# LayerNorm of mixer D: the sums over channels from one added row on VectorE instead of four chunks on TensorE

### What is the reference?

```python
def _layernorm(x, g, b):
    xf = x.astype(jnp.float32)
    mu = jnp.mean(xf, axis=-1, keepdims=True)      # over the 512 channels
    xc = xf - mu
    y = xc * lax.rsqrt(jnp.mean(xc * xc, axis=-1, keepdims=True) + EPS)
    return (y * g.astype(jnp.float32) + b.astype(jnp.float32)).astype(x.dtype)
...
    yc = _pool_mix(p_ext, pos0, pr['pool_w'][li], pr['pool_scale'][li])
    gl = ga * jax.nn.sigmoid(gg)
    gl_ext = jnp.concatenate([st_d.astype(gl.dtype), gl], axis=1)
    dc = _dwconv(gl_ext, pr['conv_d_w'][li]) + pr['conv_d_b'][li]
    yd = jax.nn.silu(_layernorm(dc, pr['d_ln_g'][li], pr['d_ln_b'][li]))
```

### What was edited?

The four chunks are added up on DVE, by three additions of 128 x 1032, and TensorE multiplies the resulting row with the ones in three products of 344 columns in place of twelve. This is done for the values (into the third area of `S`) and for the squares (in place, in `ln_row(1)`). The additions for the values stand on DVE ahead of the memset that releases `gap_zero`; those for the squares stand between the pooling work of chunk 1 and its evacuation.

```diff
             def ln_sums(which):
 
                 pe.wait_ge(evac[1], evacuated(Q0["C"] + 1 + 2 * which) - 1)
-                for ch in range(KW):
-                    if which == 1:
-                        pe.wait_ge(ln_sq, ch + 1)
-                    elif ch == 0:
-                        pe.wait_ge(ln_in, 1)
-                    for a in range(NT):
-                        rhs = dc[:, ch, a * TT:(a + 1) * TT] if which == 0 else ln_row(ch + 1)[:, a * TT:(a + 1) * TT]
-                        mmi = pe.matmul(ps[:, 3 + a, 0:TT], ones, rhs, start=(ch == 0), stop=(ch == KW - 1))
-                    mmi.then_inc(ln_prod, 1)
+                pe.wait_ge(ln_in, 1 + which)
+                for a in range(NT):
+                    mmi = pe.matmul(ps[:, 3 + a, 0:TT], ones, (ln_row(1) if which else sbf(2))[:, a * TT:(a + 1) * TT],
+                                    start=True, stop=True)
+                mmi.then_inc(ln_prod, 1)
...
             dve.wait_ge(stored, 16 * 5)
-            dve.engine_nop().then_inc(ln_in, 1)
+            link(tt(sbf(2), dc[:, 0, :], dc[:, 1, :], ADD))
+            link(tt(sbf(2), sbf(2), dc[:, 2, :], ADD))
+            tt(sbf(2), sbf(2), dc[:, 3, :], ADD).then_inc(ln_in, 1)
 
             dve.memset(sbf(0, 0, PC), 0.0).then_inc(gap_zero, 1)
-            dve.wait_ge(ln_prod, KW)
+            dve.wait_ge(ln_prod, 1)
             ts(three(ln_row(0)), pset(1), 1.0 / W, None, MUL).then_inc(evac[1], 1)
...
+                if ch == 1:
+                    for j in range(1, KW):
+                        dve.wait_ge(ln_sq, j + 1)
+                        added = tt(ln_row(1), ln_row(1), ln_row(j + 1), ADD)
+                        if j < KW - 1:
+                            link(added)
+                        else:
+                            added.then_inc(ln_in, 1)
                 dve.wait_ge(pool_prod, ch + 1)
...
                 if ch == 1:
-                    dve.wait_ge(ln_prod, 2 * KW)
+                    dve.wait_ge(ln_prod, 2)
                     ts(three(ln_row(1)), pset(1), 1.0 / W, EPS, MUL, ADD).then_inc(evac[1], 1)
```

### What does the profiler show before the change?

One profiled execution on the slowest core, in us unless ns is written; L12 is line 12 of the kernel. 1 busy time (PEld: TensorE's weight loads), 2 busy tenths in 40 slices (PEclk: granted clock), 3 DMA queues, 4 the chain that ended last, 5 costly groups with the idle time before them and its releaser, 6 DMA issues.

```text
span 1712.2 us, 21763 instructions
## 1 busy us (share of the span) xinstructions
PE 1603.7 (94%) x8142; PEld 1280.2 (75%) x8142; DVE 733.5 (43%) x989; ACT 379.4 (22%) x480; POOL 298.9 (17%) x197
## 2 busy tenths in 40 slices
PE   4799999999999999989999999995899999999967
PEld 2559999999999999878999997884444444444423
DVE  4631035776344788663223425777111111111127
ACT  3752112222101111213223223332111111111102
POOL 2011212222122222112322221000111011101021
PEclk9899999999999999999999999996899999999978
DMA  9571112231111222112232225331999999999945
GB/s 402 203 272 45 49 56 62 61 86 57 49 49 44 79 76 71 56 31 62 61 91 62 84 71 161 124 111 62 390 424 384 370 366 364 367 373 368 358 151 231
DMA packets 54086, 290.40 MB, mean 170 GB/s; under 512 B 6792, under 2 KB 6792, under 8 KB 38544
## 3 DMA queue, kind: packets, MB, share of 16 engines
q1 hardware_dynamic: 40592, 241.06, 39.4%
q0 software_dynamic: 7984, 28.91, 4.3%
q10 hardware_dynamic: 5472, 19.93, 2.8%
HBM read 239.80 MB, written 50.79 MB: 170 GB/s over the span
## 4 chain that ended last, share of the span: by engine, by line
PE 82%; DVE 6%; issue 3%; ACT 3%; DMA 3%; POOL 2%; SPq 1%; DVEq 0%; ACTq 0%; POOLq 0%
PE ps L664 45%; PE ps L869 15%; PE ps L880 8%; PE ps L745 5%; PE ps L650 2%; POOL w_lo L1191 2%; PE ps L854 2%; DMA h_f_area<-w_mod 1%; PE ps L916 1%; ACT S L1013 1%; PE ps L609 1%; ACT w_hi L958 1%; DMA xg<-h_scratch,idx 1%; PE ps L717 1%; PE ps L768 1%
## 5 line engine op out<-in xcount | busy, mean ns | idle before, releaser
L1191 POOL TENSOR_TENSOR w_lo<-raw,w_hi 128x1024 fp32r<-128x1024 f32 x92 | 223.5, 2429 | 758.8 <-ACT w_hi L958 687.5
L664 PE MATMUL ps<-h_hi,w_hi 128*128 128x344 f32 x1440 | 307.5, 322 | 14.4 <-POOL w_lo L1191 7.9
L664 PE MATMUL ps<-h_lo,w_hi 128*128 128x344 f32 x1440 | 305.6, 320 | 0.0
L664 PE MATMUL ps<-h_hi,w_lo 128*128 128x344 f32 x1440 | 304.0, 319 | 0.0
L869 PE MATMUL ps<-we,xgT 128*128 128x512 f32 x608 | 267.7, 593 | 0.0
L664 PEld LDWEIGHTS ps<-h_hi,w_hi 128*128 128x128 f32 x1440 | 240.7, 188 | 21.2 <-issue 19.8
L664 PEld LDWEIGHTS ps<-h_lo,w_hi 128*128 128x128 f32 x1440 | 243.5, 189 | 0.0
L664 PEld LDWEIGHTS ps<-h_hi,w_lo 128*128 128x128 f32 x1440 | 239.9, 188 | 0.0
L869 PEld LDWEIGHTS ps<-we,xgT 128*128 128x128 f32 x608 | 112.9, 191 | 127.5 <-issue 127.5
L1366 DVE SCALAR_TENSOR_TENSOR G<-G,sm 128x1024 f32<-128x1024 f32 x120 | 183.9, 1533 | 19.7 <-DVE G L1366 17.7
L958 ACT ACTIVATE w_hi<-raw 128x1024 fp32r<-128x1024 f32 x92 | 97.0, 1055 | 208.3 <-PE ps L664 208.3
(11 more groups left out here) (258 smaller groups left out, 1637.5 us busy)
## 6 DMA issues: line engine op xcount, KB each, us to landing
we<-w_exp SPq DMA_DIRECT2D x38, 2048.0 KB, 13.3
we<-w_exp SPq DMA_DIRECT2D x38, 1024.0 KB, 7.4
raw<-w_gate SPq DMA_DIRECT2D x32, 768.0 KB, 5.3
y_scratch<-yb ACTq DMA_DIRECT2D x38, 512.0 KB, 12.3
y_scratch<-zeros SPq DMA_DIRECT2D x64, 256.0 KB, 5.3
raw<-w_mix SPq DMA_DIRECT2D x14, 1024.0 KB, 4.8
h_f_area<-w_mod SPq DMA_DIRECT2D x8, 1024.0 KB, 23.0
m<-w_mod SPq DMA_DIRECT2D x8, 1024.0 KB, 8.7
```

The source lines that it names most:

```text
L664: mmi = pe.matmul(ps[:, 3 * s + a, 0:TT], w[:, s, k, :], rr[:, k, a, :], start=(k == 0 and x == 0), stop=(k == nk - 1 and x == 2))
L1191: pool.tensor_tensor(w_lo[:, s, :, :].rearrange("p k n -> p (k n)"), raw[:, s, :], w_hi[:, s, :, :].rearrange("p k n -> p (k n)").bitcast( ...
```

### How long did it take before?

| | us |
|---|---|
| median of 3 runs | 1715.69 |
| lowest, highest | 1715.05, 1717.78 |
| the profiled execution's own time | 1714.0 |
| span of the profiled execution | 1712.2 |
| PE busy (share of the span) | 1603.7 (94%) |
| PE weight loads busy | 1280.2 (75%) |
| DVE busy | 733.5 (43%) |
| ACT busy | 379.4 (22%) |
| POOL busy | 298.9 (17%) |

### What happened to the run time?

The edit hardly moved the run time (-0.31%).

| | before | after |
|---|---|---|
| median, us | 1717.53 (10 runs) | 1711.34 (10 runs) |
| lowest, highest, us | 1714.95, 1717.96 | 1710.22, 1714.69 |
| ratio, 95% interval | | 0.9969 [0.9960, 0.9979] |
| span of the profiled execution, us | 1712.2 | 1709.4 |
| PE busy, us | 1603.7 | 1597.6 |

The ratio is the time after by the time before. By it the change wins 5.3 us (1717.53 x 0.0031), between 3.6 and 6.9 us; the two medians differ by 6.2 us.

The account below looks back on a forecast made before the run. The prediction took TensorE, going group to group of mixer C with each sum and its DVE evacuation in order, as the bound. Gains of 2.2 + 4.0 = 6.2 us took 1715.69 to 1709.5 us, range 1707 to 1712.5.

Parts of the forecast that it names:

- The first sum: Sum of the values behind group 0 of mixer C: 5.2 us of products go, TensorE waits 3.0 more, 2.2 won.
- The second sum: Sum of the squares: additions (3.8 us) fit DVE's 5.38 us idle before the pooling product's evacuation; 4.0 us won.
- split of y: Ahead of the second sum's evacuation: DVE splits until 737.5 us, so only 4.03 us of idle time are won.
- Behind this the chain only shifts: From the second sum to the end: the 6.2 us carry through unchanged, 1715.69 to 1709.5 us.
- The way to the other side: First sum's new 3 us wait halves TensorE's clock for one group: 11.4 us more, 1721 us; slower by over 0.2%: 0.03.

### Why was the prediction right, and which step held less well?

The cause of the gain, 6.26 us in the trace and 5.3 us in the times (by the ratio; 6.2 us by the medians), is shown: each sum sends six records (2.0 us) through TensorE in place of 24 (7.1 to 7.2 us), on the path that ends last, and part of the time so freed is given up again to waits for DVE.

**The first sum: 2.2 us forecast, 2.14 us measured.** The prediction said that 5.2 us of products go and that TensorE waits 3.0 us more, as three additions of 1.26 us now stand between the last tap and the product. The six records took 1.97 us in place of 7.10, and they started 3.95 us behind the last tap in place of 0.96, 3.0 us later (2.76 us of it show as TensorE's idle time). So group 1 of mixer C started 7.34 us behind the last tap in place of 9.48. With the values alone changed the times do not show it, 0.9994 [0.9985, 1.0003] of the time before; in its trace group 1 came 1.7 us earlier, and 2.1 us without what a fall of TensorE's clock took there. That the additions lie on the path was tried with three more of them in front, which moved the start of the sum's products by 3.8 us. The Trainium skill, "VectorE: DVE Perf Modes", section on the TRN2 errata, gives an fp32 addition of two tensors as (N + 151)/0.96 ns. An estimate by that for N = 1032 is 1.232 us, and the trace agrees, with 1.23 us.

**The second sum: 4.0 us forecast, 4.12 us measured.** The prediction put the additions of the squares into a wait of DVE of 5.38 us. They took 3.76 us and left 1.69 us of it. The prediction bounded the gain by DVE's split of y: the evacuation started at 735.76 us, right behind the split, with the products done at 734.63. With the squares alone changed group 3 came 4.10 us earlier and the kernel took 0.9978 [0.9969, 0.9987] of the time before, 3.8 us.

**What bounds the second gain is broader than the prediction said.** It named the split of y ahead of the evacuation of the second sum. With the evacuation moved ahead of half the split, group 3 started 1.0 us earlier and nothing was won: TensorE stood 1.90 us ahead of the next pooling product in place of 0.88, and the ratio was 0.9973. DVE now works from 731.28 us without a pause through evacuation, split, a reciprocal of 6.60 us and the pooling of the next chunk, and all of that row ends last. The number 4.0 was right, since DVE's idle time of 4.03 us was all that this row of work could lose there. Part of the row is a meeting with GpSimd: the first half of the split took 1.97 us, before and after, beside the weight split of 2.35 us, and 0.70 us in the kernel with three more additions at each sum, where it did not meet it. Whether moving one of the two would win some of these 1.3 us was not tried.

**Behind this the chain only shifts: this step held less well.** The prediction carried its 6.2 us unchanged to the end. 6.26 us stood at 750 us, and 5.6 us were left at the start of the output projection (1043.6 and 1038.0 us; the stages ahead of the sums had come 0.5 us later in the execution after). Over the projection the distance fell to 4.1 us (1166.6 and 1162.5 us at the start of its last products), because there the granted clock averaged 0.89 over 16 us in place of 1.00: 1.5 us. All six profiled executions of kernels with the added row for the values have this dip, and the two without it, the kernel before and the one with the squares alone changed, have not. When the stage is reached does not decide it: with the values alone changed it began at 1043.2 us, nearly as before, and had the dip. So the 1.5 us may well be a cost of the first sum's change, and most of its 2.1 us. The other executions of each kernel have no trace, no experiment was made on the cause, and it stays open. At the end the spans differ by 2.8 us. The rest of that loss is no cost of the change that could be shown, since the profiled execution of before (1714.0 us) was 3.5 us quicker than that kernel's median, and that of after (1711.25 us) 0.1 us quicker. The measured ratio of 0.9969 (5.3 us, between 3.6 and 6.9) fits both the full 6.2 us and a loss of 1.5 us. The median of after, 1711.34 us, is 1.8 us above the forecast 1709.5 and inside its range; the forecast started from 1715.69 us, the median of three runs of the kernel before, and ten runs of it gave 1717.53, also 1.8 us more. That the two medians differ by just the forecast 6.2 us, though the traces lose 1.5 us in the output projection, lies within what the times scatter.

**The way to the other side was real and sized too large.** The prediction named a fall of TensorE's clock in the new wait, at 11.4 us. With the values alone changed it happened: behind 2.81 us of idle time the granted clock stood at 0.50 from 700 to 704 us, the sum's products took 2.41 us, and group 1 took 13.4 us in place of 11.4, 2.4 us in all. From 708 us on the clock was at 1.00 again, long before the group was done, and such a fall can eat the first gain (2.1 us) but not the whole. It isn't there each time: the two executions of the change itself, with the same 2.8 us, kept 1.00. In the kernel before, where TensorE idles for no more than 1.5 us at a time around the sums, it stayed at 1.00 too. Filling the waits with idle products left the ratio at 0.9964, against 0.9966 for the change beside it, and whether the idle times bring the fall stays open.

### What carries over to other kernels?

Count a saved product against the wait that the new preparation puts in its place: on an engine that has just finished the producer, every addition is on the path (here 3.8 us, of which DVE had 0.9 us free, for 5.1 us of products saved), while in an idle time of the same engine it is free (3.8 us in 5.4). The gain of a shorter wait is at most the idle time of the engine that follows, and once that is used up, moving one operation inside that engine's row wins nothing. An idle time that a change puts on TensorE can have a price of its own, here 1.5 to 2.4 us when the clock fell around it, so time such a change over many executions.

### What did the runs show of the hardware?

- The granted clock fell to 0.50 around idle times of 2.81 us in one execution and not in three others whose code is the same up to there (idle 2.76 to 2.84 us); behind 2.50 us it fell in one execution, with 12.9 us for a group in place of 11.4, and not in two others. With three more additions at each sum it fell behind 6.64 us (0.50 from 700 to 704 us).
- Three fp32 additions of 128 x 1032 took 3.76 us alone and 5.79 us when a GpSimd operation on SBUF of 2.63 us met them. The Trainium skill, "SBUF — State Buffer", section "SBUF: two separate sides", says that a DVE operation with two SBUF inputs and a GpSimd operation that reads SBUF lock each other out for a whole instruction; the trace agrees, with 2.0 us more, all of it in the third addition (3.25 us). With the change the first pooling addition meets it too (2.41 us in place of 1.23 us), off the path.
- A product of 344 fp32 columns takes two records and about 0.59 us (24 records in 7.10 us), so the twelve products of one sum weigh nearly two thirds of a group of 72 fp32r products (11.4 us).
